# Gathered expert rows handled singly instead of in pairs, from gelu to the next gather

### What does this kernel compute?

```python
def peer_ffn(x, wq, keys, u_tab, v_tab):
    ...
        q = jnp.einsum('nd,de->ne', xb, wq).reshape(blk, PEER_HEADS, 2, PEER_HALF)
        s = jnp.einsum('nhcd,hckd->nhck', q, keys).astype(jnp.float32)
        sv, si = lax.top_k(s, PEER_TOPK)
        ...
        fs, fpos = lax.top_k(cand, PEER_TOPK)
        eidx = jnp.take_along_axis(cidx, fpos, axis=-1)
        g = jax.nn.softmax(fs, axis=-1)
        act = jax.nn.gelu(jnp.einsum('nd,nhkd->nhk', xb, u_tab[eidx]).astype(jnp.float32), approximate=False)
        return jnp.einsum('nhk,nhkd->nd', (g * act).astype(xb.dtype), v_tab[eidx])
```

### What was edited?

Gelu, the weight and the diagonal are made for each row behind that row's own dot; the gather into a slot waits for that slot's products alone. The counts of the semaphores and of ScalarE's own chain follow.

```diff
                 for g in range(TURN_G):
-                    if not zero:
-
-                        pool.wait_ge(v_used, turn * SLOTS + (UNROLL * (g + 1) - SLOTS))
-
-                        pool.sem_inc(idx_go, 1)
                     for s in range(UNROLL):
                         slot = g * UNROLL + s
+                        if not zero:
+
+                            pool.wait_ge(v_used, turn * SLOTS + (slot + 1 - SLOTS))
+
+                            pool.sem_inc(idx_go, 1)
...
             def weights(g, q, weight_of, sample=False):
 
 
-                act.wait_ge(dot_sb, g * UNROLL + UNROLL)
-                nc.scalar.activation(gel[:, q, :], dots[:, q, :], ACT.Gelu).then_inc(gel_sb, 1)
-                if not (isinstance(g, int) and g < GROUPS):
-
-                    act.wait_ge(v_used, g * UNROLL + (UNROLL - GROUPS * UNROLL))
-                act.wait_ge(gel_sb, g + 1)
                 for s in range(UNROLL):
-                    own.loose(nc.scalar.activation(wts[:, q, s:s + 1], weight_of(s), ACT.Copy, scale=gel[:, q, s:s + 1]))
-                own.settle()
-                for s in range(UNROLL):
+                    act.wait_ge(dot_sb, g * UNROLL + (s + 1))
+                    gelu = nc.scalar.activation(gel[:, q, s:s + 1], dots[:, q, s:s + 1], ACT.Gelu)
+                    if s == UNROLL - 1:
+                        gelu.then_inc(gel_sb, 1)
+                        act.wait_ge(gel_sb, g + 1)
+                    else:
+                        own(gelu)
+                    if not (isinstance(g, int) and g < GROUPS):
+
+                        act.wait_ge(v_used, g * UNROLL + (s + 1 - GROUPS * UNROLL))
+                    own(nc.scalar.activation(wts[:, q, s:s + 1], weight_of(s), ACT.Copy, scale=gel[:, q, s:s + 1]))
                     out, src = (diag[:, q, s, 0:NB], cst[:, C_KRED:C_KRED + NB]) if sample else (diag[:, q, s, :], ident)
                     nc.scalar.activation(out, src, ACT.Copy, scale=wts[:, q, s:s + 1]).then_inc(diag_sb, 1)
...
-                    own.enter(h, GROUPS * UNROLL, lo)
+                    own.enter(h, GROUPS * (2 * UNROLL - 1), lo)
```

### Where does the old version spend its time?

The page is one execution under the profiler, slowest core; times in us unless marked ns, Lnnn a source line. Parts: engine busy times, 40 slices in busy tenths (PEclk is TensorE's granted clock), DMA queues, the critical chain, the costliest instruction groups (busy, mean ns, idle before and its releaser), DMA issues.

```text
span 1056.5 us, 14121 instructions
## 1 busy us (share of the span) xinstructions
PE 915.0 (87%) x4011; PEld 526.6 (50%) x4011; DVE 613.1 (58%) x1581; ACT 356.2 (34%) x1104; POOL 396.4 (38%) x448
## 2 busy tenths in 40 slices
PE   8999988899999998899998999887777777777775
PEld 6886566666576864455554555333232122222222
DVE  0001257580023788867776777677886577777664
ACT  1223144421001442743334434333423232332432
POOL 3320122232202433544444444454344454545440
PEclk9999999999999999999999999999999999999999
DMA  8984598899986599999999999999999999999994
GB/s 332 323 309 166 208 319 288 285 330 346 398 320 231 220 421 420 411 421 420 420 421 419 421 419 411 408 411 408 422 422 421 409 423 389 414 421 422 422 407 177
DMA packets 73607, 387.06 MB, mean 366 GB/s; under 512 B 9089, under 2 KB 12233, under 8 KB 39425
## 3 DMA queue, kind: packets, MB, share of 16 engines
q0 software_dynamic: 46320, 309.65, 72.1%
q1 hardware_dynamic: 22568, 70.79, 18.6%
q10 hardware_dynamic: 4656, 5.86, 1.6%
HBM read 383.23 MB, written 7.23 MB: 370 GB/s over the span
## 4 chain that ended last, share of the span: by engine, by line
PE 45%; DMA 34%; DVE 7%; issue 7%; ACT 4%; POOL 2%; POOLq 1%; SPq 1%; DVEq 0%; ACTq 0%
DMA big<-peer_uv,idx_r 29%; PE ps L1371 16%; PE ps L938 8%; PE ps L998 4%; DMA ring<-pack_kv 3%; DVE big L1977 3%; PE ps L1241 3%; PE ps L1204 3%; PE ps L976 3%; POOL big L604 1%; ACT wts L822 1%; PE ps L1226 1%; PE ps L1329 1%; ACT kv_n L826 1%; DMA pg_r<-pack_kv 1%
## 5 line engine op out<-in xcount | busy, mean ns | idle before, releaser
L1371 PE MATMUL ps<-big,kv_n 128*128 128x512 f32 x1024 | 476.6, 609 | 109.7 <-ACT kv_n L826 109.7
L604 POOL DMA_INDIRECT big<-peer_uv,idx_r x264 | 297.0, 1125 | 364.7 <-PE ps L1371 292.7
L1977 DVE CUSTOM_DVE_ANT_0 big<-big,x_n 128x1024 f32<-128x1024 f32 x256 | 312.4, 1226 | 145.9 <-DMA big<-peer_uv,idx_r 142.2
L1371 PEld LDWEIGHTS ps<-big,kv_n 128*128 128x128 f32 x1024 | 186.9, 192 | 363.2 <-issue 189.6
L816 ACT ACTIVATE gel<-dots 128x2 f32<-128x2 f32 x132 | 26.9, 204 | 388.4 <-DVE dots L1977 388.2
L826 ACT ACTIVATE kv_n<-cst,wts 128x128 f32<-128x128 f32 (+1 forms) x264 | 90.9, 391 | 4.3
L938 PE MATMUL ps<-xT_r,ring 128*128 128x264 f32 x368 | 84.8, 395 | 5.0 <-DMA xT_r<-xT 5.0
L938 PEld LDWEIGHTS ps<-xT_r,ring 128*128 128x128 f32 x368 | 71.7, 195 | 17.7 <-DMA ring<-wall 4.9
L1241 PEld LDWEIGHTS ps<-xT_r,ring 128*128 128x128 f32 x512 | 61.9, 191 | 10.5 <-issue 10.5
L822 ACT ACTIVATE wts<-gk,gel 128x1 f32<-128x1 f32 (+1 forms) x256 | 61.5, 287 | 12.1
L1241 PE MATMUL ps<-xT_r,ring 128*128 128x128 f32 (+1 forms) x512 | 64.0, 278 | 0.3 <-issue 0.3
(11 more groups left out here) (377 smaller groups left out, 927.7 us busy)
## 6 DMA issues: line engine op xcount, KB each, us to landing
ring<-wall SPq DMA_DIRECT2D x64, 512.0 KB, 7.9
ring<-pack_kv SPq DMA_DIRECT2D x52, 320.0 KB, 5.2
ring<-pack_kv POOLq DMA_DIRECT2D x44, 320.0 KB, 5.0
big<-pack_cmp POOLq DMA_DIRECT2D x42, 128.0 KB, 4.1
pg_r<-pack_kv SPq DMA_DIRECT2D x16, 320.0 KB, 9.2
pg_r<-pack_kv POOLq DMA_DIRECT2D x16, 320.0 KB, 6.9
big<-peer_uv,idx_r POOLq DMA_INDIRECT x264, 11.3
big<-wall SPq DMA_DIRECT2D x2, 2048.0 KB, 11.9
```

Source lines behind the costliest of these rows:

```text
L604: pool.indirect_dma_start(uv_rows[:, slot, :], None, a["peer_uv"], off).then_inc(uv_in[slot], 16)
L1371: return mm(ps[:, 4 + 2 * tt + c, :], at, row, start=False, stop=stop)
L1977: v.tensor_tensor_reduce(out=uv_rows[:, slot, 0:D], in0=uv_rows[:, slot, 0:D], in1=hrow, scale=1.0, scalar=0.0, op0=ALU.mult, op1=ALU.add, ...
```

### What were the times without the change?

| what | us |
|---|---|
| median of 3 runs | 1056.29 |
| lowest, highest | 1055.27, 1058.86 |
| profiled execution: span | 1056.5 |
| TensorE matmul busy | 915.0 (87%) |
| VectorE busy | 613.1 (58%) |
| ScalarE busy | 356.2 (34%) |
| GpSimd busy | 396.4 (38%) |
| gathers issued, first to last | 354.4 to 1031.9 |
| issue of a gather to landing, median | 11.3 |
| chain that ended last: gathers / matmuls by the diagonals | 29% / 16% |

### What was expected?

The prediction took transfers to bound the kernel from about 370 us on, with only dips and the end to gain: 1056.3 - 2.6 (dips) - 0.5 (end) = 1053.2 us, range 1050.0 to 1056.6.

### What happened to the run time?

New time over old: 1.0026, so close to no change.

| | median us | lowest to highest | executions |
|---|---|---|---|
| before, measured beside it | 1058.17 | 1054.16 to 1062.71 | 22 |
| after | 1060.70 | 1058.52 to 1068.12 | 22 |

The ratio after / before is 1.0026, with a 95% interval of [1.0013, 1.0038]: the change made the kernel slower by 1.4 to 4.0 us. The forecast was 1053.2 us.

A forecast was written before the change was run, and what follows sets the result against it.

The forecast's parts named there:

- the plateau is bound by transfers: From about 370 us on, slices at 408 to 423 GB/s, about 2.5 us a slot; freeing slots earlier cannot shorten this.
- bridging the dips in GB/s: Sixteenth to thirty-ninth slices: dips cost 8.1 us against 421 GB/s; one more gather queued was to win back 2.6 us.
- late slots behind a clock fall: Where TensorE's clock fell to 0.74, slots came free late and gathers moved 298 GB/s: 1.5 us lost there alone.
- 0.5 us go at the end: Last gelu to first product, 1.56 us for two rows: one weight and one diagonal fewer to wait for.
- The rival of a falling clock: Two short TensorE gaps per pair drop its clock more often; two more 2.5 us dips, about 1061 us; slower by over 0.3%: 0.08.

### Why was the prediction wrong?

**The main cause.** The change frees slots earlier, but the stream of gathers hardly depends on that: from the first landing to the last it takes 683.5 us before and 683.5 us after. Over its last 472 us one DMA engine of 16 sets the pace, and it was hardly ever short of queued rows (2.48 us a gather and 0.97 us for each of eight code fetches explain 470 of the 472); in the first 211 us, equally long in both, other transfers share the engines. So there was next to nothing to gain in the stream. At the end, making the last two diagonals singly left TensorE idle for 2.96 us instead of 1.53 ahead of the last products, its granted clock fell, and those eight matmuls took 5.40 us instead of 3.70. The tail from the last landing to the end grew from 13.0 to 14.2 us. With the last products also done by row, the tail was 10.8 us and the kernel took 1057.93 us beside 1059.60 of the kernel before (ratio 0.9985 [0.9964, 1.0005]).

**That the plateau is bound by transfers, and gathers would only queue longer: right.** Issue to landing went from 11.3 to 14.6 us. (The plateau was read as 408 to 423 GB/s; one slice in it stood at 389 and one near its end at 407.) But "transfers" were taken for the sum of 16 engines, and it is the slowest that counts.

**That bridging the dips in GB/s gives 2.6 us: this step failed.** The dips did get shallower (the deficit against 421 GB/s went from 128 to 71 GB/s, summed over the slices below it among 24), which at 26.4 us a slice is 3.6 us of transfers moved earlier. But those were transfers of the other 15 engines, and from the 79th gather on none was complete more than 0.45 us the sooner. A gather is complete with the last of its 16 shares, and the last share trailed the fifteenth by 2.5 us in the last quarter of the gathers before, by 4.9 us after: the advance of the others went into that lag. With the earlier release alone, and gelu and diagonals in pairs as before, the stream was 683.4 us and the ratio to before 1.0001 [0.9977, 1.0025].

**That late slots behind a clock fall cost 1.5 us and more each: overpriced.** The prediction took the fall to 298 GB/s in one stretch of the kernel before for lost time. In that part of the kernel before, one landing came 2.94 us after the one ahead of it, where 2.48 is the rule: 0.46 us at most. That much the change did win: there is no such landing in the kernel after, which is 0.4 us ahead from there on. It lost this again at about 1000 us, where one pitch was 3.49 us instead of 3.10; why is open.

**What sets the pace instead.** Once one DMA engine lags, each 8 KB fetch of VectorE's code delays the gathers: the time from one landing to the next is then 3.45 us instead of 2.48. With 960 empty VectorE instructions added to the kernel before, the stream grew by 9.4 us and the kernel by 9.6 us (ratio 1.0091 [1.0065, 1.0116]), although VectorE still idled 147 us for gathers. That the code and the slowest share of the gathers go through the same engine is read from the coincidence of these times and from this run, since the records do not name the engine; the 7 or 8 added fetches explain 6.8 to 7.8 of the 9.4 us, and the rest stays open.

**That 0.5 us go at the end: right as a term, but this step left out a wait.** The way from the last gelu to the products shrank from 1.56 to 1.01 us. What was missed is that the function of the last two rows still waits for both diagonals: TensorE's idle time ahead of them went from 1.53 to 2.96 us, and the fallen clock took 1.70 us back. With TensorE given other products in that gap the clock stayed up, the last eight matmuls took 3.60 us and the tail 12.7 us.

**The rival of a falling clock was named, but in the wrong place.** It was priced at two more dips of 2.5 us in the stream, about 1061 us. The measured 1060.70 us is close to that by chance. By the trace's clock records the clock fell 4 times within the stream before, and 4 and 7 times in two profiled executions of the kernel after, whose streams took 683.5 and 683.6 us: these falls cost the stream next to nothing. The one that matters came in the last products.

**What stays open.** The traces account for about 1.2 us, a little less than the least that was measured: the loss is 1.4 to 4.0 us. A second set of executions gave a ratio of 1.0009 [0.9991, 1.0026], which would be 1 us. The stage before the gathers varied by 4.8 us among the profiled executions, and the stream by 1.4 us (683.4 to 684.8) among those without added VectorE instructions. Whether the rest is more than that scatter was not settled.

### What carries over to other kernels?

A transfer that is spread over 16 DMA engines is done when the slowest is: look at when the last share lands, not at the GB/s of all, before pricing a deeper queue or a dip. A longer program can cost transfer time even on an engine that idles, if its code comes through the DMA engine that sets the pace, as seems to be the case here. And where work is cut finer, follow it into the last iteration: a wait that was left at the old size can turn the time won into idle time, and an idle TensorE may then run its next products at a lower clock.

### What did the runs show of the hardware?

- The 16 shares of a gather drift apart: the last one lands 0.40 us behind the fifteenth in the first quarter of the stream and 2.5 us (before) or 4.9 us (after) in the last. The time from one landing to the next, 2.48 us, is that of one engine with 8 packets of 8192 bytes at 0.311 us each.
- Packets of 8192 bytes, read as VectorE's code, came one for each 126 to 130 of its instructions in the part looked at; a gather packet right behind then took 968 ns instead of 311 (945 once), and the next landing came 0.9 to 1.0 us late.
- TensorE's granted clock fell in the tail of all three profiles with an idle time of 2.94 to 2.96 us ahead of the last products (eight matmuls in 5.2 to 5.4 us). It stayed at full speed there with 1.51 to 1.81 us idle (3.70 us, in three kernels), and with the gap filled by other products (3.60 us).
